# A 1-core kernel of two transformer blocks: the opening laid by feature, the sinks' gates on GpSimd, and the experts' gather moved between chunks

## The chip, the cores and the metric

One Trainium2 chip, 1 core. The metric is the device time of one execution in microseconds (us). A core has TensorE (PE in the rows; PEld is its weight load), VectorE (DVE), ScalarE (ACT), GpSimd (POOL) and SyncE (SP, which here issues every transfer). All data are f32.

## The reference, cut to what matters

`first_block` runs four layers over 256 latent tokens (x) and 256 context tokens (ctx), width D = 1024; layers 0 and 3 are window attention with sinks, 1 is latent attention, 2 an mLSTM. Each layer normalises, multiplies and shifts its input by a modulation made from c (c_ctx for the context): silu(c) @ w_ada + b_ada. `second_block` takes the 256 latent tokens through a hybrid mixer (dilated attention and a delta rule) and a mixture of 32 experts, 4 of them for each token. The output is (1, 256, 1024). What the change touches:

```python
def rmsnorm(x, g): ...
def sink_softmax(logits, sink):
    m = jnp.maximum(jnp.max(logits, axis=-1, keepdims=True), sink)
    e = jnp.exp(logits - m)
    return e / (jnp.sum(e, axis=-1, keepdims=True) + jnp.exp(sink - m))
# window attention, 16 heads of 64 over 4 key heads:
#   q, k, v, z = split(h @ w_in);  o = sink_softmax(q k^T * scale [masked], sink) @ v
#   out = (o * silu(z)) @ w_out
# one expert:  gate, up = split(h @ w1 + b1)
#   gate = min(gate, 7);  up = clip(up, -7, 7)
#   y = ((up + 1) * gate * sigmoid(1.702 * gate)) @ w2 + b2
#   out[token] += weight * y
```

## The kernel before, in words

The program is a row of blocks. Each block holds one instruction stream for each engine, written by hand, and ends in a barrier: the next block starts when every engine, SP included, has issued its last instruction of this one. Inside a block the streams wait for each other by counting semaphores (`at(name, n)` is "the n-th of this name"). Most weights come through a ring of three slots of 2 MB: SP's `load_until` (L78 to 85) waits until the slot's last user is done, then issues.

**The opening block (L574 to 662).** SP issues, in this order: the first constants (L583), x and ctx by token rows (L584, L585), the vectors by rows (L586), two 2 MB chunks of layer 0's w_ada, the first 2 MB of its w_in (L588), two more w_ada chunks (the last one has to wait until TensorE's first `multiply`, L329, frees its slot), BC (L590, broadcast to all partitions), the other constants (L591) and COND_ROWS (L592). TensorE turns the tokens to feature order (128x128 transposes, 32 of them, L610) and the vectors (3, L615), and sums the squares (L602); ScalarE squares (L447) and copies COLS (L636); VectorE copies the turned tokens to XT (8, L649). Then come silu of the three conditions (L640), the root (L482), the reciprocal (L486), the modulation's `multiply` (64 matmuls of 128x256 in two jobs, L329), its copy (L336), its turn (L343) and `take` (L361). The next block, layer 0's projection (from L1065), starts with VectorE's `norm_gain` (L497, called at L1196) and `norm_rows` (L503, called at L1197), which ScalarE's `modulate` (L508) waits for; TensorE's first products (L1127) wait for that.

**Attention (L879 to 1062).** One function serves four places. Layers 0 and 3 call it with a sink and with a gate silu(z). A unit is one pair of heads for 128 queries. Layer 0 has 32 units, of which 16 ("heavy") look at four key tiles and 16 at two; layer 3 has 16 units, all of four. In the loop, TensorE does the scores of unit i+2 (L1239), turns the probabilities of unit i (L924) and mixes unit i-1 with the values (L938). ScalarE does the exponentials of unit i+1, for each of the two heads one over the keys (L969) and one of 128x1 for the sink (L974), then copies the turned probabilities of unit i (L983). VectorE does for unit i the sum (L1023), its reciprocal (L1025) and the scaling of both heads' probabilities (L1028), then for unit i+2 the mask (L1007), the maximum (L1009) and its negative bounded by the sink (L1012), and then the gate of unit i-1, which reads the mix from PSUM (L1037). Mix i waits for gate i-2 (its PSUM bank). GpSimd has no part in it. A parameter `mods` is there that no call gives.

**Experts (L2630 and on).** The 32 experts' slots are laid in 36 blocks of 64; the experts with more than 64 tokens have two blocks. One expert's weights fill a ring of 12 chunks of 1 MB, 8 for the first products (gate and up), 4 for the second. SP (L2734 to 2741, issue L2069) brings chunk c of the next expert when the last block of this one has used chunk c. For each block TensorE does 64 matmuls over chunks 0 to 7 (`first_products`, L2915; for each chunk two of the gate half, then two of the up half), gathers the next block's tokens by a product with a 0/1 matrix (`gather_next`, L2890, 8 matmuls), scatters the block before (`scatter_last`, L2903), turns the activation (L2944) and the gathered tokens (L2898), and does the second products over chunks 8 to 11 (L2954, 32). VectorE clips the gate (L3156) and the up half (L3157) when chunk 7 is used, makes (up + 1) * gate (L3160) and, after ScalarE's sigmoid (L2788), times the sigmoid (L3163); after this come its tables for the block after next (L3087 to 3092) and the outputs (L3181). ScalarE does for each block the sigmoid, the copy of the gathered tokens (L2773), the copy of the turned activation (L2791) and that of the turned tokens (L2777). Blocks 0 to 2 are written out on TensorE, the others are a loop; block 0 has the gather followed by another step (`spread_places`, L2935).

```python
pe.wait_ge(loop["pick_ready"], i + 3)      # gather_next(i)
dve.wait_ge(used, i * 12 + 8)              # activation(i): chunk 7 of block i used
sp.wait_ge(used, last * 12 + (c + 1))      # before chunk c of the next expert is issued
```

## Time and profile before

| | us |
|---|---|
| median of 3 runs | 2396.34 (2395.21 to 2398.79) |
| the profiled execution's own time | 2398.98 |
| its span in the trace | 2397.2 |
| PE busy | 2257.3 (94% of the span) |
| DVE busy | 1207.0 (50%) |
| ACT busy | 642.8 (27%) |
| POOL busy | 36.4 (2%) |

The span runs from the first to the last instruction that the trace holds, so it is a little shorter than the execution's own time. A busy share is a mean over stages with different limits; which engine sets the time has to be read for each stage. In the rows, "L12" is line 12 of the kernel, an idle time in brackets is that of the engine just before the instruction, and the name after the arrow is what ended it.

### The profile page before, as it was taken

The numbers are of one execution on the slowest core, as the hardware profiler recorded it, in microseconds if no ns is written. First come the engines' busy times: TensorE is split into PE (matmuls) and PEld (weight loads), VectorE is DVE, ScalarE is ACT, GpSimd is POOL, SyncE is SP. The second block draws the span as 40 slices with busy tenths as digits, with TensorE's granted clock in tenths as the row PEclk, the third lists the DMA queues.
The fourth block names the chain that finished last, engine by engine and source line by source line (L and its number), as shares of the span: only waits on it lengthen the run. The fifth ranks groups of instructions, "written<-read, shape, count | busy, mean of one in ns | idle before, by whom it ended". The sixth has DMA issues, their size and how long they took to land. (4 is left out here: it accounts for less than half of the span.)

```text
span 2397.2 us, 29561 instructions
## 1 busy us (share of the span) xinstructions
PE 2257.3 (94%) x10418; PEld 1212.8 (51%) x10419; DVE 1207.0 (50%) x2797; ACT 642.8 (27%) x1469; POOL 36.4 (2%) x45
## 2 busy tenths in 40 slices
PE   7999899999999998999998899999999989999997
PEld 3455586468844567776877643333323323333332
DVE  2788647553896683437652444334333434333433
ACT  3106632343311363337332331111111111111111
POOL 0000000000000000000001000000000000000000
PEclk9999999999999998999999799999999999999999
DMA  9563024300367102330340369989989998998997
GB/s 382 209 228 118 1 91 166 142 33 34 142 250 282 66 1 75 136 106 2 105 141 36 143 245 411 421 345 422 421 359 418 421 422 361 421 421 356 422 422 329
DMA packets 115127, 569.74 MB, mean 238 GB/s; under 512 B 11840, under 2 KB 13888, under 8 KB 57312
## 3 DMA queue, kind: packets, MB, share of 16 engines
q1 hardware_dynamic: 115040, 568.60, 59.4%
q8 instruction: 53, 0.87, 0.1%
q14 instruction: 34, 0.28, 0.0%
HBM read 567.51 MB, written 1.05 MB: 237 GB/s over the span
## 5 line engine op out<-in xcount | busy, mean ns | idle before, releaser
L2915 PE MATMUL PS<-BIG,PW 128*64 128x512 f32 x2304 | 514.1, 595 | 27.5 <-DMA BIG<-in_w 26.6
L2915 PEld LDWEIGHTS PS<-BIG,PW 128*64 128x64 f32 x2304 | 159.2, 137 | 372.8 <-issue 289.8
L3156 DVE TENSOR_SCALAR PW<-PS 128x512 f32<-128x512 f32 x36 | 24.9, 691 | 486.6 <-PE PS L2915 486.6
L2954 PE MATMUL PS<-BIG,PW 128*64 128x512 f32 x1152 | 255.4, 595 | 8.6 <-ACT PW L2791 8.6
L2788 ACT ACTIVATE PW<-PW 128x512 f32<-128x512 f32 x36 | 22.7, 630 | 736.7 <-DVE PW L3156 736.7
L404 DVE SCALAR_TENSOR_TENSOR BIG<-BIG,COND_ROWS 128x1024 f32<-128x1024 f32 x128 | 153.4, 1220 | 27.0 <-DMA BIG<-in_w_ada_columns 26.7
L2954 PEld LDWEIGHTS PS<-BIG,PW 128*64 128x64 f32 x1152 | 79.1, 137 | 161.1 <-issue 144.0
L1159 PE MATMUL PS<-HT,BIG 128*128 128x512 f32 (+1 forms) x448 | 155.9, 506 | 0.0
L1159 PEld LDWEIGHTS PS<-HT,BIG 128*128 128x128 f32 x448 | 86.2, 192 | 63.9 <-issue 58.4
L696 PE MATMUL PS<-HT,BIG 128*128 128x256 f32 x512 | 113.5, 384 | 1.4 <-PEq L901 1.4
L1569 PE MATMUL PS<-BIG,HT 128*128 128x512 f32 x256 | 110.0, 592 | 0.0
L696 PEld LDWEIGHTS PS<-HT,BIG 128*128 128x128 f32 x512 | 98.5, 193 | 15.6 <-issue 2.0
L404 DVE SCALAR_TENSOR_TENSOR PW<-BIG,COND_ROWS 128x1024 f32<-128x1024 f32 x80 | 97.5, 1218 | 10.8 <-ACT COND_ROWS L1187 6.4
L969 ACT ACTIVATE PW<-PS,ST 128x512 f32<-128x512 f32 (+2 forms) x144 | 84.2, 588 | 20.0 <-DVE ST L1012 12.4
L924 PE MATMUL PS<-CONST,PW 128*128 128x128 f32 x440 | 69.5, 298 | 19.0 <-DVE PW L1028 16.0
L1009 DVE TENSOR_REDUCE ST<-PS 128x2 f32<-128x1024 f32 (+2 forms) x72 | 69.9, 971 | 32.9 <-PE PS L1429 31.3
L924 PEld LDWEIGHTS PS<-CONST,PW 128*128 128x128 f32 x440 | 49.9, 147 | 63.7 <-DVE PW L1028 58.8
L1569 PEld LDWEIGHTS PS<-BIG,HT 128*128 128x128 f32 x256 | 48.6, 190 | 61.2 <-issue 61.2
L983 ACT COPY PW<-PS 128x512 f32<-128x512 f32 (+2 forms) x144 | 63.5, 488 | 56.2 <-PE PS L924 54.5
L938 PE MATMUL PS<-PW,BIG 128*64 128x128 f32 (+1 forms) x880 | 77.0, 290 | 0.0
L2903 PE MATMUL PS<-PW,HT 64*128 64x512 f32 x288 | 71.5, 615 | 0.9 <-DVE PW L3181 0.9
L2890 PE MATMUL PS<-BIG,HT 128*64 128x512 f32 x296 | 71.7, 606 | 0.0
(533 smaller groups left out, 3137.4 us busy)
## 6 DMA issues: line engine op xcount, KB each, us to landing
BIG<-in_w SPq DMA_DIRECT2D x384, 1024.0 KB, 17.9
BIG<-in_l_w_in SPq DMA_DIRECT2D x20, 2048.0 KB, 8.3
BIG<-in_l_w_ada_columns SPq DMA_DIRECT2D x40, 1024.0 KB, 7.2
BIG<-in_w_ada_columns SPq DMA_DIRECT2D x24, 1024.0 KB, 7.3
BIG<-in_l_w_out SPq DMA_DIRECT2D x8, 2048.0 KB, 8.2
BIG<-in_w_in SPq DMA_DIRECT2D x7, 2048.0 KB, 8.2
BIG<-in_l_w_ada SPq DMA_DIRECT2D x4, 2048.0 KB, 15.2
BIG<-in_w_out SPq DMA_DIRECT2D x2, 2048.0 KB, 8.3
```

The costliest lines, as they stand in the source:

```text
L404: ins = nc.vector.scalar_tensor_tensor(w if s else PRODUCTS, w, 1.0, COND_ROWS[:, row, :], ALU.mult, ALU.mult, accum_out=modulation(l)[:, ...
L696: ins = nc.tensor.matmul(PS[:, j % 4, 0:LAT], w[:, k, (m % 4) * P:(m % 4 + 1) * P], ot[:, k, s * LAT:(s + 1) * LAT], start=(k == 0), stop= ...
L924: ins = nc.tensor.transpose(PS[:, 4 + h, j * P:(j + 1) * P], probs[:, i % 2, h, kt * P:(kt + 1) * P], ident)
L938: ins = nc.tensor.matmul(place(heads_at(i)), lhs, turned[:, i % 2, h, j * P:(j + 1) * P], start=(j == 0), stop=(j == len(kts) - 1))
L969: nc.scalar.activation(probs[:, i % 2, h, a:b], PS[:, 2 * (i % 2) + h, a:b], ACT.Exp, bias=nm[:, i % 2, h:h + 1], scale=scale, accum_out=d ...
L1009: dve_chain.link(dve, nc.vector.tensor_reduce(mx[:, i % 2, 0:2], s[:, :, a:b], AX, ALU.max))
L1159: ins = nc.tensor.matmul(PS[:, j % 4, 0:tok], *ops, start=(k == 0), stop=(k == KT - 1))
L1569: ins = nc.tensor.matmul(o, HT[:, k, m[1] * P:(m[1] + 1) * P], w[:, k, :], start=(k == 0), stop=(k == KT - 1))
L2890: ins = nc.tensor.matmul(PS[64 * g:64 * g + 64, 6, :], pick[:, a, :], htok[:, a, g * 512:g * 512 + 512], start=(a == 0), stop=(a == 1))
L2903: ins = nc.tensor.matmul(PS[:, 2 * a + g, :], spread[64 * g:64 * g + 64, a * P:(a + 1) * P], ys[64 * g:64 * g + 64, :], start=False, stop= ...
L2915: ins = nc.tensor.matmul(PS[64 * g:64 * g + 64, 4 + half, :], xt[:, c % 4, c // 4, :], W[:, c, half * F + g * 512:half * F + g * 512 + 512 ...
L2954: ins = nc.tensor.matmul(PS[64 * g:64 * g + 64, 7, :], at_[:, k % 4, k // 4, :], W[:, 8 + k // 2, k % 2 * D + g * 512:k % 2 * D + g * 512 ...
```

## The change: what it does

1. The opening. The host gives the tokens by feature (`token_columns`) and the vectors by column (`vector_columns`). SP issues the first half of the tokens, the constants, COLS and the second half of the tokens, then the rest as before. TensorE transposes nothing. Four of the eight squares stay on ScalarE, four go to VectorE, and TensorE sums them in the order in which they come. VectorE does layer 0's `norm_rows` and the first four tiles of `norm_gain` in the opening block; the two calls in the next block go away.
2. Attention with a sink. GpSimd adds the sink to the negative maximum (`shift`, 128x2), and ScalarE does one exponential of 128x2 without a bias in place of two of 128x1 with one. In heavy units ScalarE copies the mix from PSUM (`copy_heads`, at the start of its turn, two units later), GpSimd multiplies it by the gate, and VectorE's gate is left out; mix waits for that copy. The other units keep VectorE's gate. `mods` is taken out.
3. Experts. From block 1 on, the gather stands between chunks 3 and 4 of the first products. A semaphore after the gate half of chunk 7 (two matmuls before the chunk's end) lets VectorE's gate clip go. VectorE then makes gate * sigmoid and (up + 1) * that, both after the sigmoid. ScalarE copies the gathered tokens ahead of the sigmoid.

```diff
-        tok0, _, vec_rows = arena.take(TT, D), arena.take(KT * TOK), arena.take(3, P)
+        arena.take(2 * KT * TOK)
         early = consts_at["eps"][1]
         mods = Modulations([(0, 0), (0, 2)], arena.take(256), 7, [2])
+        by_act, by_dve, in_order = [0, 1, 4, 5], [2, 3, 6, 7], [0, 2, 1, 3, 4, 6, 5, 7]
...
+                sp.dma_start(XT[:, 0:4, :], t["token_columns"][:, 0:4, :]).then_inc(S["tokens_loaded"].sem, 16)
                 sp.dma_start(CONST[:, 0:early], t["consts"][:, 0:early]).then_inc(S["consts_loaded"].sem, 16)
-                sp.dma_start(tok0[:, 0:2, :], t["x"].rearrange("o (a p) d -> p (o a) d", p=P)).then_inc(S["tokens_loaded"].sem, 16)
-                sp.dma_start(tok0[:, 2:4, :], t["ctx"].rearrange("o (a p) d -> p (o a) d", p=P)).then_inc(S["tokens_loaded"].sem, 16)
-                sp.dma_start(vec_rows, t["vector_rows"].rearrange("r p n -> p r n")).then_inc(S["vectors_loaded"].sem, 16)
+                sp.dma_start(COLS[:], t["vector_columns"]).then_inc(S["vectors_loaded"].sem, 16)
+                sp.dma_start(XT[:, 4:KT, :], t["token_columns"][:, 4:KT, :]).then_inc(S["late_tokens_loaded"].sem, 16)
                 ws.load_until(sp, 2 - SLOTS)
...
+                for n, k in enumerate(in_order):
+                    if k in by_act:
+                        pe.wait_ge(*at("squares_ready", by_act.index(k) + 1))
+                    else:
+                        pe.wait_ge(*at("squares_added", by_dve.index(k) + 1))
+                    ins = nc.tensor.matmul(PS[:, 6, :], ones, SQ[:, k, :], start=(n == 0), stop=(n == KT - 1))
...
-                squares(range(2))
-                act.wait_ge(*at("c_ready", 1))
-                act_chain.link(act, nc.scalar.copy(COLS[:], PS[:, 7, 0:3 * P].rearrange("p (r n) -> p r n", r=3)))
-                squares(range(2, KT))
+                squares(by_act[0:2])
+                act.wait_ge(*at("vectors_loaded", 16))
                 act.wait_ge(*at("a_ready", 1))
                 for n, name in enumerate(("c", "c_ctx", "c_2")):
                     ins = nc.scalar.activation(COND[:, :, 27 + n], col(name), ACT.Silu)
                 ins.then_inc(S["cond_ready"].sem, 1)
+                squares(by_act[2:4])
                 root(act, PS[:, 6, :], ALL)
                 mods.copy(act, 0)
...
+                for k in by_dve:
+                    dve.wait_ge(*at("tokens_loaded" if k < 4 else "late_tokens_loaded", 16))
+                    nc.vector.tensor_tensor(SQ[:, k, :], XT[:, k, :], XT[:, k, :], ALU.mult).then_inc(S["squares_added"].sem, 1)
                 inverse(dve, ALL)
-                dve.wait_ge(*at("cond_ready", 1))
+                norm_rows(dve, ALL, range(4))
+                dve.wait_ge(*at("vectors_loaded", 16))
                 mods.take(dve, 0)
+                dve.wait_ge(*at("columns_taken", 1))
+                norm_gain(dve, 0, "l0_g_pre", 2, a=0, b=4)
...
+            copied = [sink is not None and len(u[2]) == KT // 2 for u in units]
+            n_copied = sum(copied)
...
-                        if i >= (1 if mods else 2):
-                            pe.wait_ge(*at("heads_taken", i if mods else i - 1))
+                        if i >= 2 and copied[i - 2]:
+                            pe.wait_ge(*at("heads_copied", i - 1))
+                        elif i >= 2:
+                            pe.wait_ge(*at("heads_taken", i - 1 - n_copied))
...
-                            if sink is not None:
-                                head = 2 * units[i][0] + h
-                                nc.scalar.activation(es[:, i % 2, h:h + 1], sink[:, head:head + 1], ACT.Exp,
-                                                     bias=nm[:, i % 2, h:h + 1]).then_inc(S["exp_ready"].sem, 1)
+                        if sink is not None:
+                            act.wait_ge(*at("shift_ready", i + 1))
+                            nc.scalar.activation(es[:, i % 2, 0:2], shifted[:, i % 2, 0:2], ACT.Exp).then_inc(S["exp_ready"].sem, 1)
...
+                    def copy_heads(i):
+                        if copied[i]:
+                            act.wait_ge(*at("heads_ready", i + 1))
+                            o, _, src = gate(units[i], heads_at(i))
+                            nc.scalar.copy(o, src).then_inc(S["heads_copied"].sem, 1)
...
+                        if i >= 2:
+                            copy_heads(i - 2)
...
+                        def shift(i):
+                            head = 2 * units[i][0]
+                            pool.wait_ge(*at("max_ready", i + 1))
+                            if i >= 2:
+                                pool.wait_ge(*at("exp_ready", i - 1))
+                            nc.gpsimd.tensor_tensor(shifted[:, i % 2, 0:2], nm[:, i % 2, 0:2], sink[:, head:head + 2], ALU.add).then_inc(
+                                S["shift_ready"].sem, 1)
+
+                        def gates(i):
+                            if copied[i]:
+                                pool.wait_ge(*at("heads_copied", i + 1))
+                                o, z, _ = gate(units[i], heads_at(i))
+                                pool_chain.add(nc.gpsimd.tensor_tensor(o, o, z, ALU.mult))
+
+                        shift(0)
+                        shift(1)
+                        for i in range(N):
+                            if i + 2 < N:
+                                shift(i + 2)
+                            if i >= 2:
+                                gates(i - 2)
+                        gates(N - 2)
+                        gates(N - 1)
...
-                            dve.wait_ge(*at("exp_ready", 2 * i + 2))
+                            dve.wait_ge(*at("exp_ready", i + 1))
...
                     def gates(i):
+                        if copied[i]:
+                            return
...
-                        norm_gain(dve, i, f"l{i}_g_pre", 2, a=0, b=4)
-                        norm_rows(dve, ALL, range(4))
...
+                    sigmoid(0)
+                    copy_gathered(1)
+                    copies(0)
+                    with act.Fori(1, n) as i:
+                        copy_gathered(i + 1)
+                        sigmoid(i)
+                        copies(i)
...
+                                if c == 7 and half == 0:
+                                    ins.then_inc(loop["gate_summed"], 1)
...
+                    def products_and_gather(i, load):
+                        def gather_between(c):
+                            if c == 3:
+                                gather_next(i)
+
+                        first_products(i, load, beside=gather_between)
...
+                        dve.wait_ge(loop["gate_summed"], i + 1)
+                        nc.vector.tensor_scalar(gate_, PS[:, 4, :], 7.0, None, ALU.min).then_inc(loop["gate_clipped"], 1)
                         dve.wait_ge(used, i * 12 + 8)
-                        nc.vector.tensor_scalar(gate_, PS[:, 4, :], 7.0, None, ALU.min).then_inc(loop["gate_clipped"], 1)
                         nc.vector.tensor_scalar(up, PS[:, 5, :], 7.0, -7.0, ALU.min, ALU.max).then_inc(steps, 1)
-                        dve.wait_ge(steps, i * 8 + 5)
                         dve.wait_ge(loop["gate_clipped"], i + 1)
-                        nc.vector.scalar_tensor_tensor(up, up, 1.0, gate_, ALU.add, ALU.mult).then_inc(steps, 1)
+                        dve.wait_ge(loop["sigmoid_ready"], i + 1)
+                        nc.vector.tensor_tensor(sig, gate_, sig, ALU.mult).then_inc(steps, 1)
                         dve.wait_ge(steps, i * 8 + 6)
-                        dve.wait_ge(loop["sigmoid_ready"], i + 1)
-                        nc.vector.tensor_tensor(act_, up, sig, ALU.mult).then_inc(loop["act_ready"], 1)
+                        nc.vector.scalar_tensor_tensor(act_, up, 1.0, sig, ALU.add, ALU.mult).then_inc(loop["act_ready"], 1)
```

## Rows read from the trace of the kernel before

**Rows 1.** Windows: us, PE, PEld, DVE, ACT, POOL busy (instructions), clock, DMA share, GB/s.

```profile
0.00:35.00 35.00, 19.68 (x122) 12.15 (x124) 11.93 (x19) 13.85 (x24) 0.69 (x5) 0.95 0.97 360
...
190.00:291.00 101.00, 85.75 (x706) 52.67 (x706) 81.29 (x242) 79.02 (x258) 0.00 (x0) 0.95 0.08 30
...
1390.00:2397.00 1007.00, 959.71 (x4421) 331.37 (x4421) 381.46 (x863) 144.73 (x214) 0.00 (x0) 0.99 0.95 393
```

**Rows 2.** Timeline of SP's issues in the opening: start, length, engine, line, transfer.

```profile
11.15 5.29 SPq L84 DMA_DIRECT2D BIG<-in_l_w_ada  x1
...
24.99 4.24 SPq L590 DMA_DIRECT2D BC<-in_broadcast_row  x1
...
29.87 0.64 SPq L592 DMA_DIRECT2D COND_ROWS<-in_cond_rows  x1
```

**Rows 3.** Timeline behind the opening's end: VectorE and ScalarE.

```profile
30.95 0.17 DVE L497 SCALAR_TENSOR_TENSOR GAIN<-MOD,COLS 128x8 f32<-128x8 f32 x1 [2.83 <-PEq L579]
...
31.88 3.55 ACT L508 ACTIVATE HT<-HT,MOD,GAIN 128x256 f32<-128x256 f32 x7 [5.20 <-DVE HT L503]
```

**Rows 4.** Timeline of attention: a heavy unit of layer 0, then two gates that wait.

```profile
220.81 0.16 DVE L1012 SCALAR_TENSOR_TENSOR ST<-ST 128x2 f32<-128x2 f32 x1
...
221.00 0.29 DVE L1037 TENSOR_TENSOR HT<-PS,BIG 128x128 f32<-128x128 f32 x1
...
221.00 0.69 ACT L969 ACTIVATE PW<-PS,ST 128x512 f32<-128x512 f32 x1 [0.35 <-DVE ST L1012]
...
221.21 0.15 DVE L1023 TENSOR_TENSOR ST<-ST 128x2 f32<-128x2 f32 x1
...
222.53 0.29 ACT L974 ACTIVATE ST<-BC,ST 128x1 f32<-128x1 f32 x1
...
224.11 0.16 DVE L1012 SCALAR_TENSOR_TENSOR ST<-ST 128x2 f32<-128x2 f32 x1
...
247.41 0.29 DVE L1037 TENSOR_TENSOR HT<-PS,BIG 128x128 f32<-128x128 f32 x1 [1.03 <-PE PS L938]
...
1118.31 0.29 DVE L1037 TENSOR_TENSOR HT<-PS,BIG 128x128 f32<-128x128 f32 x1 [1.82 <-PE PS L938]
```

**Rows 5.** GpSimd's groups by form: count | busy us, mean ns | idle before.

```profile
L2439 POOL TENSOR_TENSOR PW<-BIG,CONST 128x1024 f32<-128x1024 f32 x6 | 12.0, 1995 | 126.4 <-SPq L2428 95.6 <-PE PS L2461 30.9
...
L790 POOL TENSOR_TENSOR HT<-HT 128x256 f32<-128x256 f32 x7 | 5.1, 734 | 164.3 <-ACT HT L827 163.8
```

**Rows 6.** Timeline of 332 to 337: VectorE alone, then beside GpSimd.

```profile
332.23 0.42 DVE L491 TENSOR_TENSOR BIG<-BIG,PW 128x256 f32<-128x256 f32 x1
...
332.67 5.07 POOL L460 TENSOR_TENSOR BIG<-BIG 128x256 f32<-128x256 f32 x6 [331.47 <-ACT BIG L447]
332.68 1.00 DVE L492 TENSOR_TENSOR XT<-BIG,XT 128x256 f32<-128x256 f32 x1
...
336.32 0.84 DVE L492 TENSOR_TENSOR XT<-BIG,XT 128x256 f32<-128x256 f32 x1
```

**Rows 7.** Timeline of the experts: block 0 (first row), then block 1.

```profile
1428.99 0.69 DVE L3163 TENSOR_TENSOR PW<-PW 128x512 f32<-128x512 f32 x1 [1.58 <-ACT PW L2788]
...
1453.88 1.89 PE L2890 MATMUL PS<-BIG,HT 128*64 128x512 f32 x8
...
1454.10 0.69 DVE L3156 TENSOR_SCALAR PW<-PS 128x512 f32<-128x512 f32 x1 [8.22 <-PE PS L2915]
...
1454.82 0.63 ACT L2788 ACTIVATE PW<-PW 128x512 f32<-128x512 f32 x1 [21.93 <-DVE PW L3156]
...
1456.25 0.69 DVE L3163 TENSOR_TENSOR PW<-PW 128x512 f32<-128x512 f32 x1
...
1457.61 0.74 PE L2944 MATMUL PS<-CONST,PW 128*128 128x128 f32 x4
```

**Rows 8.** Timeline of a heavy expert: its last gate-and-up chunk, SP's next issue.

```profile
1777.62 1.94 PE L2915 MATMUL PS<-BIG,PW 128*64 128x512 f32 x8 [0.55 <-DMA BIG<-in_w]
...
1793.54 0.35 SPq L2069 DMA_DIRECT2D BIG<-in_w  x1
```

More of the change, by code:

```diff
@@ L876, in rope_turn, with attention @@
             dve_chain.link(dve, nc.vector.tensor_tensor(x[:, 0:LAT], x[:, 0:LAT], tmp, ALU.add))
-        def attention(units, scale, score, value, mask_of, sink, gate, together=True, mods=None, parts=1):
+        def attention(units, scale, score, value, mask_of, sink, gate, together=True, parts=1):
             probs = PW[:, 0:2048].rearrange("p (b h k) -> p b h k", b=2, h=2)
@@ L896, in heads_at @@
             def heads_at(i):
[L897 to L899 removed]
+                return PS[:, 6 + i % 2, :]
             with nc.Block() as block:
@@ L904, in _ @@
                 def _(sp):
-                    ws.load_until(sp, mods.ring(len(mods.job) - 1) + 1 if mods and mods.early < len(mods.job) else ws.done)
+                    ws.load_until(sp, ws.done)
                 @block.tensor
@@ L940, in mix @@
                         ins.then_inc(S["heads_ready"].sem, 1)
-                    def modulate(i, late):
-                        for step, j in steps[2 * i + late]:
-                            if step == "multiply":
-                                mods.multiply(pe, j)
-                            if step == "turn":
-                                mods.turn(pe, j)
                     scores(0)
@@ L983, in copies, with _ @@
                             nc.scalar.copy(turned[:, i % 2, h, 0:n], PS[:, 4 + h, 0:n]).then_inc(S["turned_copied"].sem, 1)
-                    def modulate(i, late):
-                        for step, j in steps[2 * i + late]:
-                            if step == "copy":
-                                mods.copy(act, j)
+                    def copy_heads(i):
[3 more added lines that the diff above has]
+                            nc.scalar.copy(o, src).then_inc(S["heads_copied"].sem, 1)
                     exps(0)
                     for i in range(N):
+                        if i >= 2:
+                            copy_heads(i - 2)
                         if i + 1 < N:
                             exps(i + 1)
-                        modulate(i, 0)
                         copies(i)
-                        modulate(i, 1)
+                    copy_heads(N - 2)
+                    copy_heads(N - 1)
+                if sink is not None:
+                    @block.gpsimd
+                    def _(pool):
+                        def shift(i):
[19 more added lines that the diff above has]
+                        gates(N - 1)
                 @block.vector
@@ L1037, in gates @@
                             nc.vector.tensor_tensor(o, src, z, ALU.mult).then_inc(S["heads_taken"].sem, 1)
-                    def modulate(i, late):
-                        for step, j in steps[2 * i + late]:
-                            if step == "take":
-                                mods.take(dve, j)
                     if sink is not None:
@@ L1054, in _ @@
                             gates(i - 1)
[L1055 removed]
                     gates(N - 1)
[L1058 to L1059 removed]
+            for n, k in (("scores_ready", 1), ("max_ready", 1), ("scores_used", 2), ("exp_ready", 1 if sink is not None else 0),
+                         ("shift_ready", 1 if sink is not None else 0),
+                         ("probs_ready", 2), ("probs_turned", 2), ("turned_copied", 2), ("heads_ready", 1)):
                 S[n].passed(k * N)
[L1061 to L1062 removed]
+            S["heads_copied"].passed(n_copied)
+            S["heads_taken"].passed(N - n_copied)
         def window_layer(i, need_ctx):
@@ L3282 @@
     rows = [_np.concatenate([inputs[name].reshape(k, P) for name, k in r]) for r in VECTOR_ROWS]
-    give("vector_rows", _np.stack([_np.concatenate([r, _np.zeros((P - len(r), P), r.dtype)]) for r in rows]))
+    rows = _np.stack([_np.concatenate([r, _np.zeros((P - len(r), P), r.dtype)]) for r in rows])
+    give("vector_columns", _np.ascontiguousarray(rows.transpose(2, 0, 1)))
+    tokens = _np.concatenate([inputs["x"][0], inputs["ctx"][0]])
+    give("token_columns", _np.ascontiguousarray(tokens.T.reshape(KT, P, TOK).transpose(1, 0, 2)))
     give("broadcast_row", _np.concatenate([inputs[name].reshape(-1) for name, _ in BROADCAST]))
```

69 lines of the change are left out of this document (16 added, 53 removed).

## The prediction

> **What bounds the kernel now.** First the busy time of each engine by stage [rows 1]; the reader is to see that the three stages that the change touches have three different limits. In the opening (0 to 35 us) no engine is busy for much more than half, while the transfers fill 0.97. In the attention of layer 0 (190 to 291) transfers are nearly absent (0.08), and VectorE is busy for 81.29 and ScalarE for 79.02 of 101 us. In the experts (1390 to 2397) transfers fill 0.95. Then each stage is read for the wait that ends last.
>
> **Opening.** In the timeline of SP's issues [rows 2] a 2 MB weight issue behind a full queue holds SP for 5.29 us, BC's issue starts at 24.99 only (the chunk ahead of it waits for the slot that TensorE's first multiply frees) and holds SP for 4.24, and the last issue ends at 29.87 + 0.64 = 30.51. The other engines are done earlier: when VectorE begins the next block at 30.95 it has been idle for 2.83, so its last work ended at 28.12 [rows 3]. So the barrier waits for SP. After it VectorE makes the gain and the first norm row, and ScalarE begins at 31.88.
>
> What the change does there: 32 + 3 transposes, 8 VectorE copies and the COLS copy go; four of eight squares go to VectorE; the norm rows and half the gain move into the block. None of these is on the path, which is SP's: they cost and gain nothing while SP is last. SP's own list keeps its length: consts, two token loads, one vector load (the same bytes, other order). The arithmetic will finish earlier, since the products wait no longer for 35 transposes, so the chunk that waited for a slot goes out at about 16.5 (right after the issues ahead of it) and is held for about 5.2 like its neighbour: to 21.7. BC's issue then ends when the queue has drained, between 25 and 29.23; I put 27.4 there, as the bytes are the same and the queue was 0.97 full. From BC's end to SP's last end it was 30.51 - 29.23 = 1.28, so SP ends at about 28.7 instead of 30.51: -1.8 (between 0 and -5.5: its wait for the queue gone, and 1.3 more). To it come the gain and first norm row, 31.88 - 30.95 = 0.93, that ScalarE waits for no longer. **Opening: -2.7** (between -0.9 and -6.4).
>
> **Attention with a sink.** A heavy unit (four key tiles) is one turn of 3.30 us, from 220.81 to 224.11, in which VectorE has no gap [rows 4]: 0.20 of the pitch is the gate (221.00 to 221.21). There are 16 such units in layer 0 and 16 in layer 3, 28 of them in steady turns. The gate leaves VectorE: -0.20 each. New on GpSimd are the shift (128x2) and the gate (128x128). GpSimd has rows for 128x256 (0.734) and 128x1024 (1.995) [rows 5]; the line through them gives 1.64 ns an element and 0.31 for nothing, so about 0.52 for the gate and 0.31 for the shift. These run beside VectorE and off the path, but may hold it: a VectorE 128x256 takes 0.42 alone and up to 1.00 while GpSimd runs, whose own six then come 5.07 / 6 = 0.845 apart [rows 6]. The four VectorE steps from 332.68 to 336.32 come 0.91 apart, 0.49 more than alone; for each GpSimd instruction that is 0.49 x 0.845 / 0.91 = 0.45, and for the gate with half the elements 0.23, at most, where it falls on a two-input or scaling step. Call the delay per turn d: between 0 (the gate falls on VectorE's reads of PSUM, the mask and the maximum, about half the turn) and 0.23; I take the middle, 0.12. 28 x (-0.20 + 0.12) = -2.2. At the ends VectorE's gates waited for TensorE's mix before they could run: 1.03 in layer 0, where this is so twice, and 1.82 in layer 3 [rows 4]; the next unit's normalising was queued behind them. With the gate elsewhere about 1.2 of that goes in layer 0, as the exponentials have to be waited for in place of it; in layer 3 about 1.1, of which the copy and GpSimd's gate behind its last mix take back 0.6 (0.28 + 0.52 and handing over, less 0.29): 0.5. **Attention: -3.9** (between -7.3 and -0.9, from d = 0 to 0.23).
>
> ScalarE gains a heads copy (put at 0.28, like the gate that reads the same tile, 0.29) and loses one of two sink exponentials (0.29 each), at the start of its turn where 0.35 us were idle [rows 4]: nothing, as long as the turn is longer than its own 3.30 - 0.35 = 2.95. If that cover goes, ScalarE is late next. TensorE's mix now waits for the copy of two units before, long done. The shift comes to VectorE's sum no later than the second exponential, so its wait ends first.
>
> By the Trainium skill, "SBUF — State Buffer", section "Who interferes with whom", a VectorE instruction with two SBUF inputs or in a 2-port mode and a GpSimd instruction lock each other out for the whole instruction ("the other fully blocks"). The trace agrees that VectorE is held, not that GpSimd is held as long: alone at 0.73 it ran at a pitch of 0.845 [rows 5, 6], where taking turns with 0.42 would make 1.15.
>
> **Experts.** The stage streams weights, so most blocks wait for their chunks and what TensorE saves there is nothing. Four experts have a second block. There the ring stands still: the last gate-and-up chunk of the first block is used at 1777.62, SP's next issue comes at 1793.54 [rows 8]: 15.9 us without one, while the four down chunks that are still to land are 4 x 1.05 MB at the stage's 393 GB/s [rows 1], 10.7 us. So the stream runs dry, and that stretch, all TensorE's, is on the path: four of these and the last block of all, so five places. In it the gather (1.89 with 8 matmuls) stands ahead of the transposes of the activation, and the chain after it is [rows 7]: gate clip at 1454.10, sigmoid from 1454.82, the one product behind it at 1456.25 with 0.69, transposes at 1457.61, released by the product but in truth behind gather and scatter (TensorE worked until they began). The gather moves between chunks 3 and 4, 1.72 us earlier, where in a light block a wait for a chunk hides it, and in the second block of a heavy expert it stands behind that block's first chunks, whose release starts the ring again. Then the transposes wait for the activation: the gate clip comes 0.86 earlier (two matmuls of four by the pitch of chunk 7), sigmoid 0.63 behind it, then two products instead of one behind the sigmoid (0.69 each, with 0.03 to 0.1 of handing over). The last product ends at 1456.2 to 1456.6 on the old clock, against 1457.61 for the transposes before: 1.0 to 1.34 saved, not the whole 1.72. I take 1.2. Five places: -6.0. In block 0, where the gather stays after the products and TensorE waits for the activation (the product ran at 1428.99, after VectorE's wait of 1.58 for the sigmoid, [rows 7]), the extra product behind the sigmoid costs +0.83. **Experts: -5.2** (between 0, if the ring sets its own time anyway, and -7.8 with 1.72 at five places and 0 to 0.8 for block 0).
>
> **The sum.** -2.7 - 3.9 - 5.2 = -11.8. The profiled execution's own time is 2398.98 (span 2397.2), 2.64 above the median of 2396.34. 2398.98 - 11.8 = 2387.2, and against the median's level 2384.5.
>
> **Rivals**, all at the median's level. *The opening falls free*: SP's issues are shorter than its waits, and the block ends with the arithmetic, which has its last chunk's products at about 25: -6.4 there, sum -15.5, 2380.8. For it: BC's 4.24 is pure waiting; against: the bytes ahead are the same. *The experts give nothing*: the late activation takes the gather's place, or the stream catches up after every stop (it ran at 0.95 over the stage); sum -6.6, 2389.7. *ScalarE becomes the bound of the heavy unit*: 2.95 - 0.28 + 0.28 and each wait's handing over at 0.1 fill the 3.30 already, so turns stay; the attention gives its ends only and the sum is about -8, 2388.4. *Slower*: GpSimd's two instructions hold VectorE for their whole length in every heavy unit, d = 0.31 + 0.52 and some handing over, 0.87; then 28 x (0.87 - 0.20) - 1.7 = +17.1 and the sum is -2.7 + 17.1 - 5.2 = +9.2, 2405.5. It decides from d = 0.54, where 28 x (d - 0.20) reaches the 9.6 that the rest gives. For it: VectorE's 1.00 against 0.42 beside GpSimd; against it: GpSimd's pitch, and about half of VectorE's turn reads PSUM.
> By the Trainium skill's section named above this last is what would come out if every GpSimd instruction met a locked step.
>
> **How the numbers follow.** 0.2% of this time, 4.8 us, is about what a measurement can tell from no change. Chances: the forecast 0.55 (2384.5, with 4 us either way); the opening free 0.13; the experts' gain absent 0.15; ScalarE 0.08; slower 0.09. From 2376 (the opening free with d near 0) to 2392.5 (experts' gain absent with d near 0.23) about 0.85 of this lies. Faster by over 0.2% (under 2391.5) are the first two cases and most of the third and fourth: 0.80; same 0.11; slower 0.09.
>
> **What the changed profile would show.** Right: SP's last issue of the opening at about 28.7 with ScalarE's first modulation just behind the barrier; heavy units at about 3.22 with GpSimd at about 0.5 a gate; in heavy experts the transposes right behind the scatter, and SP's next issue about 1.2 us sooner after the last gate-and-up chunk. Wrong: heavy turns at 3.30 or more (longer scaling at L1028 would show GpSimd's hold; a gap ahead of VectorE's sum released by ScalarE would show ScalarE); the opening's end held by BC at 30.5 as before; TensorE waiting at the transposes for as long as the gather took; or transfers' share between experts unchanged though the stops are shorter.

## The result, and the profile of the kernel after

The changed kernel takes 2372.14 us (median of 4, 2370.69 to 2373.84) against 2395.78 for the kernel before: ratio 0.9907, 95% interval 0.9881 to 0.9933. In a second series it was 2372.96 (6 runs) beside 2396.8, ratio 0.9919 (0.9894 to 0.9944). The forecast was 2384.5 with a range from 2376.0 to 2392.5: right in sign, half of the size, and 3.9 us outside the range. (Equal executions of the kernel before differ by more than 10 us, 2385 to 2399 beside that second series, and their mean granted clock with them, 0.985 to 0.977; both of its profiles, and the medians, are of the longer ones.)

Where the profiled 25.2 us (spans 2397.2 and 2372.0) went is seen by following the same instruction of TensorE in both traces:

| TensorE begins | before | after | after - before |
|---|---|---|---|
| first scores of layer 0 | 191.17 | 188.76 | -2.41 |
| projection behind layer 0's attention | 290.65 | 282.07 | -8.58 |
| near its end (L686; after: L674) | 323.70 | 313.22 | -10.48 |
| first scores of layer 3 | 1063.24 | 1052.34 | -10.90 |
| behind layer 3's attention (L804; L792) | 1123.09 | 1109.11 | -13.98 |
| first product of the experts (L2915; L2926) | 1408.41 | 1390.73 | -17.68 |
| span's end | 2397.2 | 2372.0 | -25.2 |

Three of the steps are the changed stages. But 1.9 us fall in the projection from 290.65 to 323.70 and 3.7 between 1123 and 1408, where not one instruction was changed.

**The opening** (timeline of the kernel after; SP's issues, then VectorE's last and ScalarE's first work):

```profile
20.05 7.49 SPq L591 DMA_DIRECT2D BC<-in_broadcast_row  x1
27.59 0.56 SPq L592 DMA_DIRECT2D CONST<-in_consts  x1
28.18 0.64 SPq L593 DMA_DIRECT2D COND_ROWS<-in_cond_rows  x1
...
23.76 0.17 DVE L497 SCALAR_TENSOR_TENSOR GAIN<-MOD,COLS 128x8 f32<-128x8 f32 x1
29.24 4.04 ACT L508 ACTIVATE HT<-HT,MOD,GAIN 128x256 f32<-128x256 f32 x8 [6.67 <-PEq L580]
```

Against [rows 2, 3]: BC's issue starts 4.94 earlier and holds SP for 7.49 instead of 4.24. VectorE is done at 23.93, SP at 28.82 (30.51 before), and ScalarE begins at 29.24 instead of 31.88: 2.64 gained. The barrier still waits for SP.

**A heavy unit's turn** (timeline of the kernel after):

```profile
219.03 0.16 DVE L1023 SCALAR_TENSOR_TENSOR ST<-ST 128x2 f32<-128x2 f32 x1
...
219.11 0.16 DVE L1034 TENSOR_TENSOR ST<-ST 128x2 f32<-128x2 f32 x1
219.22 0.27 ACT L970 COPY HT<-PS 128x128 f32<-128x128 f32 x1 [0.34 <-PE PS L929]
219.27 0.20 POOL L990 TENSOR_TENSOR ST<-ST,BC 128x2 f32<-128x2 f32 x1 [2.55 <-DVE ST L1023]
...
219.42 0.46 POOL L997 TENSOR_TENSOR HT<-HT,BIG 128x128 f32<-128x128 f32 x1
219.51 1.04 DVE L1039 TENSOR_SCALAR PW<-PW,ST 128x512 f32<-128x512 f32 x2
...
222.19 0.16 DVE L1023 SCALAR_TENSOR_TENSOR ST<-ST 128x2 f32<-128x2 f32 x1
```

The turn is 3.16 instead of 3.30 [rows 4]. From the maximum's bound to the sum it is 0.08 where it was 0.40 with the gate between. GpSimd's gate (0.46) falls on the scaling of the probabilities, a pair of which takes 1.04; in the second and third turns of the layer, before GpSimd's first gate, that pair takes 0.88 and the turn is 2.99. So the gate's absence is worth 0.31 a turn, and GpSimd takes back 0.16.

**A heavy expert** (timeline of the kernel after, its last gate-and-up chunk to SP's next issue):

```profile
1758.16 1.94 PE L2926 MATMUL PS<-BIG,PW 128*64 128x512 f32 x8 [0.55 <-DMA BIG<-in_w]
1759.29 0.69 DVE L3172 TENSOR_SCALAR PW<-PS 128x512 f32<-128x512 f32 x1 [15.02 <-PE PS L2926]
1760.01 0.63 ACT L2793 ACTIVATE PW<-PW 128x512 f32<-128x512 f32 x1 [7.52 <-DVE PW L3172]
1760.03 1.99 PE L2914 MATMUL PS<-PW,HT 64*128 64x512 f32 x8
...
1760.75 0.68 DVE L3177 TENSOR_TENSOR PW<-PW 128x512 f32<-128x512 f32 x1
1761.47 0.69 DVE L3179 SCALAR_TENSOR_TENSOR PW<-PW 128x512 f32<-128x512 f32 x1
1762.22 0.75 PE L2964 MATMUL PS<-CONST,PW 128*128 128x128 f32 x4 [0.20 <-DVE PW L3179]
```

The scatter stands right behind chunk 7, and the transposes wait 0.20 for VectorE. SP's next issue comes at 1772.64: the stop is 14.48 us, where it was 1793.54 - 1777.62 = 15.92 [rows 8].

**TensorE's clock.** The rest is here. Windows of the kernel before, over the last units of layer 0's attention and the projection behind them (the third number from the right is the granted clock):

```profile
280.00:288.00 8.00, 5.26 (x44) 3.16 (x44) 5.37 (x21) 5.08 (x22) 0.00 (x0) 0.98 0.01 2
288.00:296.00 8.00, 7.34 (x33) 6.07 (x33) 0.76 (x3) 0.49 (x2) 0.00 (x0) 0.59 0.00 0
```

The same work in the kernel after:

```profile
271.00:279.00 8.00, 5.57 (x52) 3.26 (x48) 5.55 (x23) 5.31 (x23) 0.58 (x3) 1.00 0.00 0
279.00:287.00 8.00, 6.82 (x43) 5.63 (x44) 1.44 (x6) 1.39 (x4) 0.00 (x0) 1.00 0.01 2
```

TensorE was about as busy ahead of it (5.26 and 5.57 of 8 us), but in the kernel before the clock then fell from 2.4 to 1.2 GHz for most of 8 us, and in the kernel after it did not. Summed over windows of 1 us (busy time x the part of the clock not granted), the kernel before lost 41.1 us of TensorE's time in this way, the kernel after 30.8. So up to 10 of the 25 us are the clock's.

### The profile page after: what moved, and what is told of

Read it like the earlier page. It is cut to its first block and busy times, and to the rows that moved or that the text cites. A ratio compares the mean times of both kernels' runs of the same rounds, so it can differ in the third digit from the quotient of the medians.

```text
span 2372.0 us, 29484 instructions
## 1 busy us (share of the span) xinstructions
PE 2240.4 (94%) x10383; PEld 1204.8 (51%) x10384; DVE 1200.5 (51%) x2761; ACT 587.0 (25%) x1413; POOL 59.2 (2%) x125
## 5 line engine op out<-in xcount | busy, mean ns | idle before, releaser
L2926 PE MATMUL PS<-BIG,PW 128*64 128x512 f32 x2304 | 514.6, 594 | 15.6 <-DMA BIG<-in_w 15.1
L2926 PEld LDWEIGHTS PS<-BIG,PW 128*64 128x64 f32 x2304 | 161.3, 137 | 353.9 <-issue 299.9
L404 DVE SCALAR_TENSOR_TENSOR BIG<-BIG,COND_ROWS 128x1024 f32<-128x1024 f32 x128 | 153.4, 1220 | 25.5 <-DMA BIG<-in_w_ada_columns 25.2
L2778 ACT COPY BIG<-PS 128x512 f32<-128x512 f32 x37 | 21.6, 585 | 554.3 <-PE PS L2901 554.3
```

Source lines behind the costliest of these rows:

```text
L404: ins = nc.vector.scalar_tensor_tensor(w if s else PRODUCTS, w, 1.0, COND_ROWS[:, row, :], ALU.mult, ALU.mult, accum_out=modulation(l)[:, ...
L2926: ins = nc.tensor.matmul(PS[64 * g:64 * g + 64, 4 + half, :], xt[:, c % 4, c // 4, :], W[:, c, half * F + g * 512:half * F + g * 512 + 512 ...
```

## The experiments

**One part at a time (e1, e2, e3), and the kernel before again (e4).** The diffs are those parts of the change, with nothing else:

```diff
# e1: part 1 alone
+                sp.dma_start(XT[:, 0:4, :], t["token_columns"][:, 0:4, :]).then_inc(S["tokens_loaded"].sem, 16)
...
# e2: part 2 alone
+            copied = [sink is not None and len(u[2]) == KT // 2 for u in units]
...
# e3: part 3 alone
+                        products_and_gather(i, load)
...
```

> Part 1 alone, the other two as before. If the parts add and the opening's stage keeps its own gain: ScalarE's first modulation at 29.2 instead of 31.9 and the total 2.7 us shorter. If TensorE's granted clock falls at other places whenever the program is shifted by a few us: the stage gives 2.7, and the rest of the total moves by several us more, up or down, with no changed instruction there; stretches at half clock will then stand at other places than in the kernel before. By the forecast: -2.7.

> Part 2 alone. By the forecast -3.9. By the trace of the whole change: heavy units at 3.155 instead of 3.30 and layers 0 and 3 together about 8 us shorter. If the full clock right behind layer 0's attention (2.75 us) belongs to this part, it is here too and the total is about 11 shorter; if it came from the shift by the opening, the projection behind it is at half clock for its first 6 us as in the kernel before, and the total is about 8 shorter.

> Part 3 alone. Nothing differs ahead of 1390 us. By the trace of the whole change: each of the four stops of the expert ring 1.44 us shorter, the end 1.5, together about -7.3 with up to 0.7 either way from the transfers; block 0's late activation costs nothing as the ring is behind it. By the forecast: -5.2, with +0.8 for block 0. A rival: the +0.27 of each block in which TensorE sets the pace adds up (22 blocks, +6) and nearly nothing is gained.

> The kernel before, unchanged, for a second profile. If TensorE's granted clock depends on the program alone, the stretches at half clock (195 to 203, 287 to 295, 898 to 913, 1154 to 1165, 1263 to 1268, 1390 to 1408 us) stand where they stood and the time lost in them is the same. If it also depends on when the execution began, some of them are shorter, longer or gone, and the total differs by as much with equal instructions.

| kernel | median, runs | ratio (95%) | TensorE time lost to the clock |
|---|---|---|---|
| before | 2395.19, 23 | | 41.1 (second profile: 40.6) |
| e1, part 1 | 2387.91, 12 | 0.9976 (0.9962 to 0.9990) | 24.7 |
| e2, part 2 | 2379.57, 6 | 0.9943 (0.9926 to 0.9960) | 21.6 |
| e3, part 3 | 2388.68, 12 | 0.9971 (0.9954 to 0.9988) | 42.3 |

The parts don't add: 7.3 + 15.6 + 6.5 = 29.4 us of medians, against 23.6 for all three, and e2's 15.6 is more than either number expected of it. e1 tells why. Its opening gave 2.31 us by 68.90 and 2.17 by the first scores of layer 0, nearly as in the whole change, but its profiled span is 2381.6, 15.6 less than before (the profiled execution is the second fastest of e1's twelve; by the medians it is 7.3): layer 0's unchanged attention and what follows had full clock where the kernel before had half. Windows of e1, around its projection, which begins at 286.18:

```profile
275.50:283.50 8.00, 5.20 (x46) 3.06 (x44) 5.75 (x24) 5.76 (x24) 0.00 (x0) 1.00 0.01 2
283.50:291.50 8.00, 7.21 (x45) 5.96 (x46) 1.10 (x5) 1.40 (x4) 0.00 (x0) 1.00 0.00 0
```

With equal instructions, an attention that began 2.17 us earlier kept its clock to its end and behind it. All six profiles with the new opening (after, e1, e9 to e12) have full clock there; of the eight with the old one, seven (before, e3 to e8) have a stretch at half clock that begins between 283 and 287 us. So the full clock behind layer 0 does not need part 2. The eighth is e2, which has full clock there too, but e2 also lacked the stretch at 72 to 80 us, ahead of anything it changes: the place in the program alone does not fix the stretches. e4 and e3 have them all where the first profile had them, up to 1390 us. A window of e4:

```profile
288.00:296.00 8.00, 7.34 (x34) 6.02 (x31) 0.76 (x3) 0.21 (x2) 0.00 (x0) 0.62 0.00 0
```

The mean granted clock of every execution is on record too. e3, which changes nothing ahead of the experts, has both kinds of execution that the kernel before has: 8 of 12 at 0.976 to 0.979 (before: 15 of 23 at 0.977 to 0.980), the rest at 0.982 to 0.984 (0.981 to 0.985). Of e1 four stand at 0.975 to 0.977 and eight at 0.982 to 0.985; all six of e2 stand at 0.982 to 0.986, and all ten of the kernel after (with e9) at 0.980 to 0.983. So the program moves the clock, and equal executions differ by themselves as well.

e3 gives the experts' stops cleanly: they are 14.48, and the span is 2389.9, 7.3 less than in the first profile of the kernel before, of which 0.4 lie ahead of the experts. Beside e4, of its own series, it is 5.2 less: from their first product to the end the experts take 981.9 us in e3 and 987.1 in e4, where the first profile had 988.8. What the stage gains besides its stops thus differs by 2 us between equal executions.

The kernels at equal clock give the attention. The turns of e1's layer 0 (old attention, full clock from the second on) against those of the kernel after: 13 turns of 3.30, 42.9, became 40.7; the four turns behind them, where the light units begin, 11.72 became 10.25. e1's layer 3 against e2's, both without a low stretch there: 42.9 became 40.7 again, the last turn 3.30 became 1.92, and from the last reciprocal to the next block it is 1.0 longer, as ScalarE's copy and GpSimd's gate stand behind the last mix. Together -2.2 - 1.5 - 2.2 - 1.4 + 1.0 = -6.3.

**A shift with nothing gained (e5).**

```diff
+                        for _ in range(2):
+                            dve_chain.link(dve, nc.vector.tensor_tensor(HT[:, 0, :], XT[:, 0, :], XT[:, 0, :], ALU.mult))
                         norm_gain(dve, i, f"l{i}_g_pre", 2, a=0, b=4)
```

> The kernel before with two VectorE products of 128x512 that nobody reads put ahead of the next block's first gain: all behind them comes about 1.4 us later, and nothing else is changed. If a stage's time does not depend on when it begins, the total is 1.4 us longer. If the granted clock depends on when a stage begins, the stretches at half clock (195 to 203, 287 to 295, 898 to 913, 1154 to 1165 us and the others) stand elsewhere, and the total differs from +1.4 by several us, most likely to the shorter side, since the kernel before lost 41 us of TensorE time to them and the opening alone, with a shift of 2.3 us, only 25.

2396.08 (12 runs) against 2399.94 beside it, ratio 0.9994 (0.9981 to 1.0007): added work on the path is not measurably slower. In the trace TensorE's first product comes 1.07 us later than in the first profile of the kernel before and the first scores of layer 0 0.35 later (1.0 to 1.4 later than in e6 to e8, of its own series, which have the same opening). Every stretch up to 1322 stood within a microsecond of where it had been, and then one ended early. Windows of e5:

```profile
1328.00:1346.00 18.00, 15.31 (x75) 8.77 (x74) 14.36 (x45) 10.31 (x39) 0.00 (x0) 0.53 0.01 2
1346.00:1360.00 14.00, 10.97 (x60) 8.37 (x61) 4.52 (x15) 3.16 (x11) 0.00 (x0) 0.88 0.44 149
```

and of the kernel before:

```profile
1328.00:1346.00 18.00, 15.32 (x75) 8.76 (x74) 14.34 (x45) 10.30 (x39) 0.00 (x0) 0.52 0.01 2
1346.00:1360.00 14.00, 11.70 (x49) 8.26 (x50) 4.14 (x14) 2.94 (x10) 0.00 (x0) 0.52 0.33 106
```

The first 18 us are the same, in the next 14 the clock came back. By the experts e5 is 5.3 ahead of the kernel before, though it does more. The expected shift of most stretches did not come. That the clock moved with the added work shows in the executions: ten of e5's twelve have a mean granted clock of 0.980 or 0.981, of the seventeen of the kernel before beside it one, with ten at 0.978 or 0.979 and six at 0.983 or 0.984. It need not be a shift of the start: e6 below, whose attention begins no later, has the same stretch ended early.

**What in part 2 gives the turn (e6, e7).**

```diff
# e6: only the shift and the single sink exponential
-            copied = [sink is not None and len(u[2]) == KT // 2 for u in units]
+            copied = [False for u in units]
# e7: only the heads; exps and normalise keep the two sink exponentials
-                            act.wait_ge(*at("shift_ready", i + 1))
...
```

> Of part 2 only GpSimd's shift and the single sink exponential; all gates stay on VectorE. If the turn of a heavy unit is VectorE's, it stays at 3.30 us, or a little longer if the shift holds VectorE; if the two sink exponentials on ScalarE were part of the chain, it is shorter by up to 0.3. The ends of the attention, where VectorE's gates waited for the mix, stay as before (waits of 1.0 and 1.8).

> Of part 2 only the copy of the heads by ScalarE and the gate on GpSimd; sinks as before. If the gate's leaving VectorE makes the shorter turn: 3.16 as in the whole change, and the shorter turns at both ends are here too. If ScalarE becomes the bound with two sink exponentials and the copy (2.95 + 0.27 = 3.22 and its waits), the turn is 3.22 or more.

e6: every steady turn 3.30, no gain. The single exponential (0.20 instead of two of 0.29) only makes ScalarE idle longer. In e7 turns of 3.19 and 3.26 follow each other. Timeline of e7, two of its turns:

```profile
216.35 1.08 DVE L1048 TENSOR_SCALAR PW<-PW,ST 128x512 f32<-128x512 f32 x2
216.41 0.74 POOL L1010 TENSOR_TENSOR HT<-HT,BIG 128x128 f32<-128x128 f32 x1 [2.85 <-ACT HT L983]
...
219.22 0.27 ACT L983 COPY HT<-PS 128x128 f32<-128x128 f32 x1 [0.20 <-PE PS L941]
...
219.54 1.15 DVE L1048 TENSOR_SCALAR PW<-PW,ST 128x512 f32<-128x512 f32 x2
219.56 0.46 POOL L1010 TENSOR_TENSOR HT<-HT,BIG 128x128 f32<-128x128 f32 x1 [2.41 <-ACT HT L983]
```

The gate that begins 0.02 behind the scaling's start keeps its 0.46, and the pair of scalings takes 1.15; the one that begins 0.06 behind it takes 0.74 itself, and the pair 1.08. Single scalings, in this order: of the kernel before, with no gate beside it; of the kernel after, begun 0.09 behind the gate; of e7, begun 0.02 ahead of it; and the second of a pair of e7, begun while the gate of 0.74 runs:

```profile
221.59 0.49 DVE L1028 TENSOR_SCALAR PW<-PW,ST 128x512 f32<-128x512 f32 x1
219.51 0.65 DVE L1039 TENSOR_SCALAR PW<-PW,ST 128x512 f32<-128x512 f32 x1
219.54 0.75 DVE L1048 TENSOR_SCALAR PW<-PW,ST 128x512 f32<-128x512 f32 x1
216.75 0.68 DVE L1048 TENSOR_SCALAR PW<-PW,ST 128x512 f32<-128x512 f32 x1
```

Without the merged sink ScalarE's copy of the heads comes later, and the gate with it. The mean turn is 3.225, the second theory's number but not its cause: VectorE has no gap, its pair of scalings is longer than the 1.04 of the whole change by as much as the turn is (0.04 and 0.11), and ScalarE still waits 0.20 for the mix. So the merge gains nothing alone and 0.07 a turn beside the heads.

**The gather without the early clip (e8).**

```diff
-                        dve.wait_ge(loop["gate_summed"], i + 1)
+                        dve.wait_ge(used, i * 12 + 8)
                         nc.vector.tensor_scalar(gate_, PS[:, 4, :], 7.0, None, ALU.min).then_inc(loop["gate_clipped"], 1)
...
+                        nc.vector.tensor_tensor(act_, up, sig, ALU.mult).then_inc(loop["act_ready"], 1)
```

> Of part 3 only the moved gather; the activation as before (gate clip after the whole of chunk 7, one product behind the sigmoid). By the forecast's working the transposes wait for the activation, which ends 0.8 to 0.9 later than with the early clip: each stop of the ring 15.92 - 1.44 + 0.7 = 15.2 us or so, and the experts gain 3.5 instead of 7.3. If the activation is not what the transposes wait for, the stops are 14.2 (the whole 1.72 gone).

(ScalarE's changed order of copies is in e8 as well.) The stops are 15.29, as worked out; but from the first product to the end the experts take 996.5 us, where the old experts took 988.8 in the first profile of the kernel before and 990.8 to 992.5 in e5 to e7, of e8's own series: not 3.5 gained but 4 to 6 lost. The transposes wait longer in every block. Timeline of e8:

```profile
1838.80 0.69 DVE L3174 TENSOR_TENSOR PW<-PW 128x512 f32<-128x512 f32 x1
1839.54 0.74 PE L2959 MATMUL PS<-CONST,PW 128*128 128x128 f32 x4 [1.01 <-DVE PW L3174]
```

From block to block it is 26.89 where TensorE sets the pace, against 25.81 before and 26.08 after, and that is most blocks: in the kernel before only two or three ahead of each stop wait for their chunks and come up to 29.9 apart, in e8 one or two. The added 0.27 of the change is taken up by the lead that the ring has over TensorE; 1.08 a block is more than the lead, and fewer blocks are left that wait for chunks. So the early clip is no addition to the moved gather; the gather alone is a loss.

**The changed kernel again, and two steps further (e9 to e12).**

```diff
# e10: BC, CONST and COND_ROWS leave the opening block for the head of the next
                     else:
+                        sp.dma_start(BC[:], t["broadcast_row"].partition_broadcast(P)).then_inc(S["late_loaded"].sem, 16)
...
# e11: light units too
-            copied = [sink is not None and len(u[2]) == KT // 2 for u in units]
+            copied = [sink is not None for u in units]
# e12: both
```

> The changed kernel as it is, on the chip and beside the runs of before that the next three share, for a second profile and more times. If most of its gain beyond the stages (some 8 us) is the place of the stretches at half clock, and that place varies between executions, its times spread over several us and the median lies up to 5 above the 2372 of its first four; if the places are fixed by the program, it repeats 2371 to 2374 with the same stretches.

> The changed kernel with BC, the rest of the constants and COND_ROWS issued at the head of the next block instead of at the end of the opening. If SP's issues are what ends the opening, its barrier falls from 28.9 to about 24.1 (VectorE's gain, 23.76 + 0.17, is last then) and ScalarE's first modulation from 29.24 to about 24.4; TensorE's first products follow at 25.6 if the first weights have landed by then: 4 to 5 us less in that stage. A rival: the transfers are the limit, COND_ROWS or a weight chunk lands later than its reader wants it, and less than 2 us are left when layer 0's attention begins.

> The changed kernel with ScalarE's copy and GpSimd's gate for the units of two key tiles too, 16 in layer 0. If the turn of 2.34 us is made by VectorE's gate waiting for the mix (0.34 of waiting in each turn), it falls to about 2.1 and layer 0 is about 3.5 shorter. A rival: ScalarE's copy, which has 2.34 - 1.77 of free time in a turn, waits for the mix in the same place, and the turn stays or grows.

> Late loads and all gates together. If both stages gain as above, 8 us less than the changed kernel at equal clock; the clock's stretches may add or take several us.

| kernel | median of 6 (all) | ratio to before (95%) |
|---|---|---|
| e9, after again | 2372.96 (2371.98 to 2378.51) | 0.9919 (0.9894 to 0.9944) |
| e10, late loads | 2371.14 (2368.80 to 2373.49) | 0.9910 (0.9886 to 0.9935) |
| e11, all gates | 2366.60 (2364.01 to 2368.88) | 0.9887 (0.9862 to 0.9911) |
| e12, both | 2363.69 (2360.97 to 2365.55) | 0.9878 (0.9854 to 0.9902) |

e9 repeats the gain. Its stretches are not quite those of the first profile (half clock from 192 to 200 instead of 193 to 197, 32.3 us lost instead of 30.8), and again none behind layer 0.

e10 shows that SP held the opening. Its timeline:

```profile
24.47 3.37 SPq L1102 DMA_DIRECT2D BC<-in_broadcast_row  x1
24.49 4.04 ACT L508 ACTIVATE HT<-HT,MOD,GAIN 128x256 f32<-128x256 f32 x8 [1.86 <-PEq L580]
25.73 10.77 PE L1134 MATMUL PS<-HT,BIG 128*128 128x512 f32 x21 [2.43 <-DMA BIG<-in_l_w_in]
...
56.23 1.23 DVE L404 SCALAR_TENSOR_TENSOR PW<-BIG,COND_ROWS 128x1024 f32<-128x1024 f32 x1 [9.45 <-DMA BIG<-in_l_w_ada_columns]
```

ScalarE begins 4.75 earlier than in the changed kernel. Of that 3.5 are left at the first scores of layer 0: VectorE's sums now wait for a weight chunk, so the transfers are late next, as the rival had it in kind, though not in size. By the medians e10 is 1.8 us ahead of e9, less than the runs of either spread. e11 turns the light unit from 2.34 into 1.89 us, twice the expected gain of 0.24, and layer 0's attention from 94.6 (e9) to 88.9. e12 takes 9.3 us off the changed kernel's 2372.96, about the sum of both, and beats both kernels.

## Why the prediction was wrong

Step by step, at equal clock:

| term | forecast | measured |
|---|---|---|
| opening | -2.7 | -2.6 |
| attention, steady turns | -2.2 | -4.4 |
| attention, ends | -1.7 | -1.9 |
| experts, five stops | -6.0 | -7.2 |
| experts, block 0 | +0.8 | 0 |
| experts, the rest of the stage | 0 | -0.3 (e3 beside e4: +2.0) |
| sum | -11.8 | -16.4 |
| TensorE's clock, in the profiled executions | not counted | about -8.8 |

**Opening.** Right in mechanism and size: SP was last before and after, 28.82 against the 28.7 expected. The rival "the opening falls free" did not come; e10 shows what it would have been worth (3.5 us at the first scores).

**Attention.** The mechanism was right, the term for a steady turn mis-sized twice. "0.20 of the pitch is the gate" took the step from the gate's start to the sum's; but the gate also stood 0.19 behind the maximum's bound, and without it the sum comes 0.08 behind that: 0.31 freed. The delay d, taken as 0.12 from bounds 0 and 0.23, was 0.16. So -0.145 a turn and not -0.08, and the whole 0.31 in the two turns of each layer that come before GpSimd's first gate: together -4.4.

The rival of the full lock did not come at its price, but the rows bear out the lock. Whichever of gate and scaling begins second takes longer by what is left of the other, less some 0.2 (0.14 where the gate is second): in the kernel after 0.37 of the gate is left and the first scaling takes 0.65 instead of 0.49; in e7 0.48 is left and it takes 0.75, and where the gate begins second, with 0.42 of the scaling left, it takes 0.74 instead of 0.46. This agrees with the Trainium skill, "SBUF — State Buffer", section "Who interferes with whom", that the one that comes second is blocked until the other is done. What was wrong in the rival is the price of 0.87: the shift ends ahead of the scaling (219.47 against 219.51), and the gate begins 0.09 ahead of it, so that a turn pays 0.16. The prediction's sign against the lock was misread too: by an estimate from these rows 0.73 and 0.42, less 0.2 and 0.14, take turns at 0.81 and not at 1.15, near the 0.845 that was seen.

ScalarE's rival did not come: in e7 the turn has its number, but VectorE still sets it. (Its sum was wrong as well: with the ends kept it is -2.7 - 1.7 - 5.2 = -9.6 and not about -8, so 2386.7 and not 2388.4.)

**Experts.** Right in place (five stops) and kind, low in size: 1.44 a stop, since the transposes waited only 0.20, where 1.0 to 1.34 was worked out and 1.2 taken (1457.61 - 1456.2 is 1.41, so the working's own upper end was nearer). Block 0's late activation was counted on the path, and does not show: from the first product to the issue that ends the first stop it is 194.5 us by the mean of the six profiles with the new experts and 196.2 by that of the seven with the old, a little more than the 1.44 of the stop. The ring's lead hides it, as it hides the 0.27 of each block. The stage as a whole gained 7.5 us in the two first profiles and 5.2 in e3 beside e4, so the sum holds to some 2 us. Here the picture of the stage was wrong too: "most blocks wait for their chunks" holds for two or three ahead of each stop, the others are TensorE's. That did not hurt the sum, but it was luck: with an activation 0.8 later the same picture would have forecast a gain for what e8 shows as a loss.

**The step that failed** is the sum itself: -2.7 - 3.9 - 5.2 is taken from the time before, so all that no instruction of the change touches is put at its old time, without a reason, and no rival gives it a price. The granted clock stood in the windows of the kernel before (0.95 in the opening and in layer 0's attention [rows 1]), and the profiled execution of the kernel after is about 8.8 us shorter than its terms make it, with 10.3 us less of TensorE's time lost to the clock. The terms themselves were low by 4.6 us, most of it the steady turns (-4.4 for -2.2) and the stops (-7.2 for -6.0). At -16.4 they would have put the time at 2379.9, inside the range; the clock took it out below. That the remainder is the clock's is shown where instructions are equal (e1, the projection behind layer 0); elsewhere it is what is left when the terms are taken off. That 8.8 us of it belong to this change in every execution is not shown: beside e9, four executions of the kernel before had a mean granted clock of 0.984 or 0.985 and took 2385.2 to 2387.1, and e9's median, at 0.980 to 0.982, is 13.8 us below theirs; it is 24.5 below that of the other seven, at 0.977 to 0.979.

**Open.** What decides where the clock falls was not settled. It moves when the program ahead of a stage changes (e1), but e2 and e9 show that equal instructions ahead do not fix it to the microsecond. The Trainium skill, "TensorE: Matmul & The Clock Gate", section "Part 1: The HAM clock gate", says that how many products run at the low clock is run-variable, as what watches the activity runs free of the kernel's start. The runs here agree as far as they go: equal executions with a mean clock of 0.977 to 0.985, and e9's stretch from 192 to 200 where the first profile of the same kernel had 193 to 197.

## What to carry to other kernels

Count the stretches at half clock in the windows of the kernel before, and what TensorE loses in them, before forecasting a small change: an opening that was 2.2 us shorter made the whole 7.3 shorter by the medians, so a range must be that much wider, and a gain is to be read stage by stage and not from the total. When an instruction leaves a chain, take the distance between its two neighbours with and without it, not its own pitch. And when work is moved off the wait of a ring, look at the pace of the blocks that don't wait: what is added to them is free only up to the ring's lead.

## What was not expected of the hardware

The granted clock stood at 1.2 GHz for 6.8 us behind the light units of layer 0 in the kernel before, and at 2.4 GHz in the same place when the attention began 2.17 us earlier (e1), with TensorE busy for 5.26 and 5.20 of the 8 us ahead. GpSimd's 128x128 product took 0.46 us and a 128x2 sum 0.20, less than the 0.52 and 0.31 worked out from larger ones. The product took 0.74 when VectorE's scaling had begun 0.06 ahead of it, and a scaling that began 0.09 behind it took 0.65 instead of 0.49.
